# Hybrid decoder block on eight cores: three attention value units ahead of the key units, and a triangular inversion spread over seven beats

## The chip, the cores and the metric

One Trainium2 chip. The program runs on all eight NeuronCores, each computing 256 of the 2048 output rows from the whole sequence before them; no data passes between cores. The metric is the device time in microseconds of the slowest core.

## What is computed

One layer `x + RMSNorm_post(Mixer(RMSNorm_pre(x)))`, with x of 2048 x 1024 in float32. A projection of the normalised input feeds three mixers: a gated DeltaNet (branch A), differential attention with ALiBi (B), and a short gated convolution (C). The parts that matter here:

```python
qkv = silu(causal_dwconv(qkv_pre, conv_w))         # A: keys and values of all 2048 rows
lower = where(strict, (k_beta @ k.T) * decay, 0)   # per head and chunk: a Gram matrix with decays
sol = triangular_solve(lower + eye, [v_beta, k_beta * exp(g)])
state = state * g_last + k_dec.T @ v_new           # a scan over the chunks
p = softmax(q k^T + alibi); out = (p[0] - lam * p[1]) @ v     # B: needs keys and values of all rows
```

The reference scans chunks of 64 rows; the kernel takes 16 chunks of 128 rows.

## The kernel before

Every engine runs an order written out by hand, and semaphores tie the orders together. VectorE and GpSimd do elementwise work, ScalarE activations and copies, TensorE matmuls; SyncE's queue (SP) issues most transfers and ScalarE's queue the stores of projected rows. A wait anywhere in an order holds up all that is written behind it on that engine.

**Units and beats.** `FULL` (L64) lists 16 units of 128 projected columns: k0 to k3 and v0 to v3 of branch A, then K0 to K3 and V0 to V3 of the attention. A block is a unit times 512 rows (`rb` 0 to 3): 24 matmuls of 128x128 by 512 columns, since each float32 product is made of three (`mm3`). The weight of a unit is loaded (`load_wide`, SP), its high part copied by ScalarE (`wide_high`), its low part subtracted by GpSimd (`wide_low`), and TensorE's `full_block` waits for that. The last eight units, four blocks each, are the 32 beats, `BEATS[n]`, n = 0 to 31. In beat n TensorE computes the block, VectorE (`take_block`) brings it out of PSUM, and ScalarE (`beat_block`) stores it. A value block goes straight to `stage`, from there to `v_saved`: one store of 256 KB. A key block goes to `raw`, ScalarE copies its high part into `stage` and stores it, GpSimd subtracts (`staged` to `k_low`), and ScalarE stores the low part one beat later (`beat_low`): two stores of 256 KB, one more ScalarE and one more GpSimd instruction. So beats 0 to 15 are key beats and 16 to 31 value beats (`K_BEATS` is 16).

**Chunks in the beats.** With c = n - 2, beats 2 to 17 also carry the chunks: SP's `load_gram` brings the keys of a chunk (`kT`) and a row of decays (`dec`), GpSimd adds a mask, TensorE transposes the keys and forms the Gram matrix, ScalarE copies the transposed keys (`ktok_a`) and forms the decays, VectorE multiplies (`chunk_low`, chunk n - 4 in beat n), and SP stores `ktok_all` and `low_all`. TensorE's Gram of beat n waits for `chunk_low` of beat n on VectorE, which stands behind everything of beat n - 1 on that engine.

**Inversions in the beats.** VectorE inverts the 32x32 diagonal blocks of eight chunks at a time, row by row from 1 to 31: `inverse_rows`, two or four small instructions a row, wider with each row. `INV_FROM, INV_BEATS = (13, 20), (6, 8)`: the first inversion is in beats 13 to 18, the second in 20 to 27. `inverse_groups` deals the rows out; with six groups they are 1-12, 13-18, 19-23, 24-26, 27-29, 30-31; with seven 1-10, 11-17, 18-21, 22-24, 25-27, 28-29, 30-31; with eight the last is 31 alone. SP loads the blocks (`load_blocks`: four issues, L683), ScalarE transposes the finished inverse into `inv_prod` (`invert_turn`), and SP stores both forms (`store_inverse`, L688 and L691). `inverse_start` of the second inversion waits for both stores of the first. SP's order in one beat is:

```python
for n, (u, rb) in enumerate(BEATS):
    if rb == 0 and u + 1 < len(FULL): load_wide(WIDE.index(u + 1))
    ...                                    # load_gram, load_blocks(0), store_ktok, store_low
    if c == TILES + 2: load_own(0); load_own(1)
    if n == INV_FROM[0] + INV_BEATS[0]: store_inverse(0)
    if c - 2 == TILES - 1: load_blocks(1)  # n == 19; waits for inv_done of the first inversion
    if n == INV_FROM[1] + INV_BEATS[1]: store_inverse(1)
```

**The end of the beats.** The last 260 input columns are copied to `xo_hi` (ScalarE, over `raw[0]`) and `xo_lo` (VectorE, over `inv_prod`, so in beat 31 and after both stores of the second inversion). TensorE's next work, the own blocks, waits for both.

## Time and profile before

| | |
|---|---|
| median of 3 runs | 882.32 us (880.84 to 885.07) |
| the profiled execution | 883.97 us |
| its spans, core 0 to core 7 | 874.7, 867.5, 875.3, 866.5, 875.6, 880.0, 872.7, 882.1 us |
| TensorE (PE) busy on core 7 | 824.2 us, 93% |
| VectorE (DVE), ScalarE (ACT), GpSimd (POOL) | 500.9, 354.0, 384.0 us |

A span runs from a core's first instruction to its last, and the profile is of the slowest core, core 7. Times in a timeline are from the start of the span. A busy TensorE is not one at its peak, since its matmuls overlap. An "x2" row merges instructions, from the first start to the last end.

### The profile page before, as it was taken

To read this page: it belongs to the slowest core of one execution; us is meant where nothing else is said; L and a number is where in the kernel's file an instruction comes from. 1 tells how busy PE (TensorE), PEld (TensorE's weight loads), DVE (VectorE), ACT (ScalarE), POOL (GpSimd) and SP (SyncE) were. 2 spreads that over 40 slices of the span, in tenths; PEclk is the share of its full clock that TensorE was granted. 3 is DMA by queue.
4 is the path that set the end of the run, shared out by engine and by line. 5 is a ranking of instruction groups with operands and counts; after the bars stand their busy time and mean duration, and the time that the engine had idled before them with its cause. 6 is when DMAs were issued, how large, how long until landed. Compare 5 with 4: busy or idle time off the path is not lost.

```text
span 882.1 us, 13733 instructions; the slowest of 8 cores (866.5 to 882.1 us)
## 1 busy us (share of the span) xinstructions
PE 824.2 (93%) x5193; PEld 720.2 (82%) x5193; DVE 500.9 (57%) x936; ACT 354.0 (40%) x676; POOL 384.0 (44%) x226
## 2 busy tenths in 40 slices
PE   4999999999998979999999999999995899999887
PEld 2677888888887867878889999998994799989785
DVE  4883958566221289398723345546324756554792
ACT  5761213111565544201141434144324565656641
POOL 3781210220443433012367756666545666534740
PEclk9999999999999989999999999999997999999899
DMA  7421321124798976733796678666688676619931
GB/s 205 156 96 48 120 72 72 72 78 114 179 239 207 250 213 178 157 117 107 193 253 200 170 199 220 177 162 192 189 190 256 198 162 177 194 38 271 308 131 48
DMA packets 113905, 145.71 MB, mean 165 GB/s; under 512 B 32240, under 2 KB 80560, under 8 KB 110384
## 3 DMA queue, kind: packets, MB, share of 16 engines
q1 hardware_dynamic: 105120, 121.73, 50.6%
q10 hardware_dynamic: 8720, 23.11, 8.2%
q8 instruction: 42, 0.69, 0.4%
q14 instruction: 23, 0.19, 0.1%
HBM read 108.08 MB, written 36.73 MB: 164 GB/s over the span
## 4 chain that ended last, share of the span: by engine, by line
PE 67%; DMA 12%; DVE 10%; SPq 4%; issue 3%; ACT 2%; POOL 1%; DVEq 0%; ACTq 0%; POOLq 0%
PE bank L975 16%; PE bank L976 15%; PE bank L977 15%; PE bank L981 8%; DMA low_all<-dec 4%; DMA w_slot<-w_own 3%; PE bank L1222 2%; DVE inv_prod L1756 2%; PE bank L1257 2%; DMA Ts<-diag 2%; PE bank L1015 2%; PE bank L1243 2%; SPq L683 1%; DVE inv_Tt L1944 1%; DVE s_buf L1759 1%
## 5 line engine op out<-in xcount | busy, mean ns | idle before, releaser
L856 POOL TENSOR_TENSOR w_r<-w_slot,w_r 128x1024 fp32r<-128x1024 f32 x68 | 179.2, 2635 | 228.1 <-ACT w_r L1353 225.2
L975 PE MATMUL bank<-xT_hi,w_r 128*128 128x512 f32 x512 | 206.3, 403 | 14.0 <-DVE xT_lo L1759 11.2
L977 PE MATMUL bank<-xT_hi,w_r 128*128 128x512 f32 x512 | 201.7, 394 | 0.0
L976 PE MATMUL bank<-xT_lo,w_r 128*128 128x512 f32 x512 | 201.6, 394 | 0.0
L975 PE MATMUL bank<-xo_hi,w_r 128*128 128x256 f32 (+1 forms) x448 | 131.7, 294 | 12.3 <-POOL w_r L856 10.9
L1353 ACT ACTIVATE w_r<-w_slot 128x1024 fp32r<-128x1024 f32 (+1 forms) x74 | 74.7, 1029 | 168.7 <-DMA w_slot<-w_full 84.2
L975 PEld LDWEIGHTS bank<-xT_hi,w_r 128*128 128x128 f32 x512 | 97.8, 191 | 37.7 <-DVE xT_lo L1759 13.0
L976 PE MATMUL bank<-xo_lo,w_r 128*128 128x256 f32 (+1 forms) x448 | 126.6, 283 | 0.0
L977 PE MATMUL bank<-xo_hi,w_r 128*128 128x256 f32 (+1 forms) x448 | 126.3, 282 | 0.0
L977 PEld LDWEIGHTS bank<-xT_hi,w_r 128*128 128x128 f32 x512 | 97.4, 190 | 21.0
L976 PEld LDWEIGHTS bank<-xT_lo,w_r 128*128 128x128 f32 x512 | 97.7, 191 | 20.6 <-issue 1.0
L975 PEld LDWEIGHTS bank<-xo_hi,w_r 128*128 128x128 f32 x448 | 85.1, 190 | 15.0 <-POOL w_r L856 11.5
L976 PEld LDWEIGHTS bank<-xo_lo,w_r 128*128 128x128 f32 x448 | 85.2, 190 | 0.8 <-issue 0.5
L977 PEld LDWEIGHTS bank<-xo_hi,w_r 128*128 128x128 f32 x448 | 85.1, 190 | 0.0
L1759 DVE SCALAR_TENSOR_TENSOR stage<-raw,vec,stage 128x2048 f32<-128x2048 f32 x24 | 64.6, 2693 | 0.9
L856 POOL TENSOR_TENSOR raw<-raw,stage 128x512 fp32r<-128x512 f32 x16 | 17.8, 1114 | 83.9 <-ACT stage L1353 83.9
L2122 DVE CUSTOM_DVE_ANT_0 s_buf<-bank,alibi 128x512 f32<-128x512 f32 x64 | 40.0, 669 | 18.8 <-PE bank L1222 18.5
L856 POOL TENSOR_TENSOR pairM<-low,consts 128x512 f32<-128x512 f32 x16 | 20.5, 1284 | 69.0 <-DMA ktok<-ktok_all 69.0
L1756 DVE TENSOR_TENSOR state<-state_d,bank 128x512 f32<-128x512 f32 x15 | 10.3, 687 | 69.9 <-PE bank L981 69.9
L1756 DVE TENSOR_TENSOR inv_prod<-inv_Tt,inv_L 128x2 f32<-128x2 f32 (+45 forms) x122 | 45.1, 409 | 7.9 <-DMA inv_L<-low_all 7.8
L1756 DVE TENSOR_TENSOR raw<-bank,rs_pre 128x512 f32<-128x512 f32 x36 | 24.0, 686 | 42.6 <-PE bank L977 37.2
L856 POOL TENSOR_TENSOR wb_lo<-wb_raw,wb_hi 128x512 fp32r<-128x512 f32 x24 | 36.9, 1568 | 19.2 <-ACT wb_hi L1353 19.2
(214 smaller groups left out, 1498.2 us busy)
## 6 DMA issues: line engine op xcount, KB each, us to landing
w_slot<-w_own SPq DMA_DIRECT2D x56, 512.0 KB, 5.0
kv_saved<-stage ACTq DMA_DIRECT2D x8, 1024.0 KB, 3.9
k_in<-k_parts SPq DMA_DIRECT2D x8, 1024.0 KB, 12.1
w_slot<-w_full SPq DMA_DIRECT2D x14, 512.0 KB, 4.9
stage<-x_pieces SPq DMA_DIRECT2D x6, 1024.0 KB, 5.3
wb_raw<-w_branch SPq DMA_DIRECT2D x24, 256.0 KB, 6.0
kT<-kv_saved SPq DMA_DIRECT2D x16, 256.0 KB, 5.9
dec<-cum_rows SPq DMA_DIRECT2D x16, 256.0 KB, 6.1
```

Source lines behind the costliest of these rows:

```text
L856: return pool.tensor_tensor(out_, a, b, op)
L975: pe.matmul(dst, lhs[0], rhs[0], start=first, stop=False)
L976: pe.matmul(dst, lhs[0], rhs[1], start=False, stop=False)
L977: return pe.matmul(dst, lhs[1], rhs[0], start=False, stop=last)
L981: last = pe.matmul(dst[:, h * P:(h + 1) * P], lhs[:, h, :], rhs[:, h, :], start=True, stop=True)
L1015: last = pe.matmul(bank[AB_BANK + rb][0:4 * H, :], w_ab[:, k, :], x[:, k, rb * R:(rb + 1) * R], start=start, stop=stop)
L1222: last = pe.matmul(bank[n % SCORE_BANKS][:, 0:w], q_in[:, h, m, part, t * P:(t + 1) * P].bitcast(F32R), k_in[h % 2][:, m, g * R:g * R + w] ...
L1243: last = pe.transpose(dst[:, k * P:(k + 1) * P], s_buf[j % 2][:, 0, at:at + P], ident)
L1353: return act.activation(out_, in_, func, **kw)
L1756: return dve.tensor_tensor(out_, a, b, op)
L1759: return dve.scalar_tensor_tensor(out_, a, s, b, op0, op1)
L2122: dve.tensor_tensor_reduce(s_buf[p][:, m, g * R:g * R + w], bank[n % SCORE_BANKS][:, 0:w], alibi[:, t, g * R:g * R + w], 1.0, -3e38, ALU.a ...
```

## The change

V0, V1 and V2 move ahead of K0 to K3; V3 stays last. Beats 0 to 11 are then value beats, 12 to 27 key beats, 28 to 31 value beats. `K_BEATS` becomes the list of key beats, and the counters of `staged` and `k_low` go by the place in it. The copy to `xo_hi` moves from beat 18 to beat 30. The first inversion has seven groups, in beats 13 to 19, the second is in beats 21 to 28. `load_blocks(1)` stays in beat 19; `store_inverse(0)` moves from 19 to 20, so it now comes behind `load_blocks(1)`, `load_wide` of the unit of beat 24, and `load_own(0)` and `load_own(1)`.

```diff
-        + [("K", h, COL_ATT + BW + h * P) for h in range(H)] + [("V", h, COL_ATT + 2 * BW + h * P) for h in range(H)])
+        + [("V", h, COL_ATT + 2 * BW + h * P) for h in range(H - 1)] + [("K", h, COL_ATT + BW + h * P) for h in range(H)]
+        + [("V", H - 1, COL_ATT + 2 * BW + (H - 1) * P)])
-BEAT_UNIT = [kind for kind, _, _ in FULL].index("K")
+BEAT_UNIT = [kind for kind, _, _ in FULL].index("V")
+K_BEATS = [n for n, (u, _) in enumerate(BEATS) if FULL[u][0] == "K"]
-INV_FROM, INV_BEATS = (13, 20), (6, 8)
+INV_FROM, INV_BEATS = (13, 21), (7, 8)
-                if n < K_BEATS:
+                if n in K_BEATS:
-                    pool.wait_ge(staged, len(CONVS) + n + 1)
+                    pool.wait_ge(staged, len(CONVS) + K_BEATS.index(n) + 1)
-                    act.wait_ge(staged, len(CONVS) + n + 1)
+                    act.wait_ge(staged, len(CONVS) + K_BEATS.index(n) + 1)
-                act.wait_ge(k_low, n + 1)
+                act.wait_ge(k_low, K_BEATS.index(n) + 1)
-                if 0 <= n - 1 < K_BEATS:
+                if n - 1 in K_BEATS:
-                if n == K_BEATS + 2:
-                    for m in range(K_BEATS - RB, K_BEATS):
+                if n == K_BEATS[-1] + 3:
+                    for m in K_BEATS[-RB:]:
                         act.wait_ge(*block_stored(m))
                     f(xo_hi[:, :, :], xT_hi[:, :, SEQ - OWN_W:], ACT.Copy).then_inc(xo_done, 1)
-                    if kind == "K" and u > BEAT_UNIT:
+                    if kind == "K":
                         block_free(dve, BEATS.index((u, rb)))
```

## Rows read from the trace of the kernel before

**Rows 1.** The cores: span, mean granted TensorE clock.
```profile
core 7: 882.1 us, clock 0.982
```

**Rows 2.** PE timeline, core 7: start, us, instruction, idle before and releaser.
```profile
278.87 0.66 PE L1068 MATMUL bank<-consts,kT 128*128 128x128 f32 x4 [2.60 <-DMA kT<-kv_saved]
...
318.62 2.08 PE L981 MATMUL bank<-kT 128*128 128x128 f32 x8 [3.08 <-DVE dec L1756]
...
329.75 1.16 PE L981 MATMUL bank<-kT 128*128 128x128 f32 x8 [1.33 <-DVE dec L1756]
...
338.42 1.16 PE L981 MATMUL bank<-kT 128*128 128x128 f32 x8 [1.60 <-DVE dec L1756]
...
379.80 0.50 PE L975 MATMUL bank<-xT_hi,w_r 128*128 128x512 f32 x1 [0.74 <-POOL w_r L856]
```

**Rows 3.** A window: length, busy PE, PEld, DVE, ACT, POOL, PEclk, DMA share, GB/s.
```profile
280.00:290.00 10.00, 10.00 (x46) 8.38 (x46) 1.62 (x4) 6.59 (x27) 5.03 (x4) 0.83 0.88 246
```

**Rows 4.** DVE timeline of core 7, first inversion.
```profile
312.40 0.16 DVE L1756 TENSOR_TENSOR inv_prod<-inv_Tt,inv_L 128x1 f32<-128x1 f32 x1 [2.47 <-DMA inv_L<-low_all]
...
319.08 3.60 DVE L1756 TENSOR_TENSOR inv_prod<-inv_Tt,inv_L 128x91 f32<-128x91 f32 x2
...
357.22 1.20 DVE L1944 TENSOR_REDUCE inv_Tt<-inv_prod 128x16 f32<-128x496 f32 x2
```

**Rows 5.** DVE timeline of core 7, second inversion and the end of the beats.
```profile
368.70 0.91 DVE L1922 MEMSET inv_Tt<- 128x1024 f32 x1 [5.23 <-DMA diag<-inv_prod]
...
375.13 0.16 DVE L1756 TENSOR_TENSOR inv_prod<-inv_Tt,inv_L 128x1 f32<-128x1 f32 x1 [5.33 <-DMA inv_L<-low_all]
...
377.52 2.36 DVE L1756 TENSOR_TENSOR inv_prod<-inv_Tt,inv_L 128x28 f32<-128x28 f32 x2
...
382.04 0.35 DVE L1756 TENSOR_TENSOR inv_prod<-inv_Tt,inv_L 128x66 f32<-128x66 f32 x2
...
383.12 0.39 DVE L1756 TENSOR_TENSOR inv_prod<-inv_Tt,inv_L 128x91 f32<-128x91 f32 x2
...
387.37 0.56 DVE L1756 TENSOR_TENSOR inv_prod<-inv_Tt,inv_L 128x162 f32<-128x162 f32 x2
...
392.17 0.72 DVE L1756 TENSOR_TENSOR inv_prod<-inv_Tt,inv_L 128x242 f32<-128x242 f32 x2
...
399.01 1.76 DVE L1756 TENSOR_TENSOR inv_prod<-inv_Tt,inv_L 128x338 f32<-128x338 f32 x2
...
411.65 1.20 DVE L1944 TENSOR_REDUCE inv_Tt<-inv_prod 128x16 f32<-128x496 f32 x2
...
418.22 0.69 DVE L1756 TENSOR_TENSOR stage<-bank,rs_pre 128x512 f32<-128x512 f32 x1 [3.83 <-PE bank L977]
420.14 2.08 DVE L1972 CAST xo_lo<-xT_lo 128x2080 fp32r<-128x2080 f32 x1 [1.23 <-DMA diag<-inv_prod]
423.66 0.69 DVE L1756 TENSOR_TENSOR stage<-bank,rs_own 128x512 f32<-128x512 f32 x1 [1.44 <-PE bank L977]
```

**Rows 6.** SP queue timeline of core 7: start, us the issues took.
```profile
299.47 7.15 SPq L683 DMA_DIRECT2D inv_L<-low_all  x3
...
360.68 0.53 SPq L691 DMA_DIRECT2D diag<-inv_prod  x1
362.64 7.27 SPq L683 DMA_DIRECT2D inv_L<-low_all  x4
369.95 0.83 SPq L577 DMA_DIRECT2D w_slot<-w_full  x1
370.83 0.90 SPq L629 DMA_DIRECT2D w_slot<-w_own  x2
```

**Rows 7.** Page: GpSimd's subtraction of a key block; busy, mean ns, idle before.
```profile
L856 POOL TENSOR_TENSOR raw<-raw,stage 128x512 fp32r<-128x512 f32 x16 | 17.8, 1114 | 83.9 <-ACT stage L1353 83.9
```

**Rows 8.** ACT and POOL timeline of core 7: the weight of beat 24.
```profile
376.23 1.06 ACT L1353 ACTIVATE w_r<-w_slot 128x1024 fp32r<-128x1024 f32 x1 [15.57 <-DMA w_slot<-w_full]
...
377.36 2.38 POOL L856 TENSOR_TENSOR w_r<-w_slot,w_r 128x1024 fp32r<-128x1024 f32 x1 [24.63 <-ACT w_r L1353]
```

More of the change, by code:

```diff
@@ L514, in build @@
         KEYS_U = [u for u, (kind, _, _) in enumerate(FULL) if kind == "k"]
-        KS = [u for u, (kind, _, _) in enumerate(FULL) if kind == "K"]
-        K_BEATS = RB * len(KS)
         def stage_free(e, u):
```

## Prediction, before the changed kernel was run

> **What bounds the kernel now.** I read the spans of the cores first: the slowest, core 7, took 882.1 us [rows 1], and the time to beat is its. TensorE is busy for 93% of it, so a gain must come out of a wait of TensorE or out of its clock. Then I read TensorE's timeline through the beats, which run from about 218 to 423.6 us on core 7. A beat costs 423.66 - 418.22 = 5.44 us without chunk work [rows 5] and about 1.4 us more with it, and between them stand five waits [rows 2]: 2.60 us in beat 9, for a chunk's keys; 3.08, 1.33 and 1.60 us in beats 14, 15 and 16, for VectorE's product of the chunk; 0.74 us ahead of beat 24, for GpSimd's part of the weight. After the first, the granted clock in the window is 0.83 of 2.4 GHz: part of it ran at 1.2 GHz, a loss of 0.17 x 10 = 1.7 us [rows 3]. Last I followed VectorE, SP and GpSimd from beat 13 to 31, because the change moves their work there [rows 4 to 8]. What to see: the second inversion fills VectorE from 375.13 to 412.85 us, its stored result releases the copy to `xo_lo` at 420.14, that ends at 422.22, and TensorE finishes beat 31 at about 423.6 [rows 5]. The cover at the end of the beats is 1.4 us.
>
> **Beats 0 to 17: what the change gives.** Twelve beats write 256 KB less each, and shed one ScalarE copy and one 1.11 us GpSimd subtraction [rows 7]; those two had idle time around them and are worth nothing there. The transfers are not: the wait in beat 9 ends with a load that SP issues only once earlier stores have landed and freed their tiles. A chunk beat of before moves some 1.66 MB (keys, decays, two stores of chunk data, a quarter of a weight, two key stores), and the change takes 15% off. I take the 2.60 us and the 1.7 us of clock as gone: 4.3 us. Bounds: 0 and 4.3.
>
> The first inversion's groups shrink; I price its rows by the starts of the same rows in the second inversion, of which [rows 5] shows the ones that matter most. Group one loses rows 11 and 12: 383.12 - 382.04 = 1.08 us [rows 5]. Its start waited 2.47 us for its load [rows 4], which SP issues after stores that should land earlier now; I take 1.2 of the 2.47 (bounds 0 and 2.47). Both come off the 3.08 us of beat 14: 2.3. Group two hardly changes in size (+0.15). Group three was rows 19 to 23 and becomes 18 to 21: 392.17 - 387.37 less 0.60 for the block taken in between is 4.20 us, against about 5.9; that covers the 1.60 us of beat 16. Together 2.3 - 0.15 + 1.6 = 3.7 us (bounds 2.5 and 5). In all beats 0 to 17 give 8.0 us.
>
> **Beats 18 to 31: what it costs.** All times here are on the clock of before; the 8.0 us slide everything forward alike. The first inversion ended at 358.42 [rows 4]. Its last two groups were 5.67 + 4.47 us in beats 17 and 18; by the same starts they become three of 4.97 + 3.90 + 4.47 in beats 17 to 19: +3.2. A chunk product and a block now stand ahead of the last group: +1.2. Three key subtractions of GpSimd run beside it, which I price below at 0.6 each of their 1.11: +1.9. It ends at 364.7. SP's `load_blocks(1)` waited for a store until 362.64 and now waits for this; its four issues take 7.27 us [rows 6], to 372.0. Then come the issues of the weight (0.83) and of two own weights (0.90), and only then the two stores of the first inverse (0.53 each): the last is issued at 374.2 instead of 360.68. It took 8.0 us to land then, until the memset at 368.70 [rows 5]; the second inversion's took 5.0. Now 1.5 MB of weights are ahead of it; I take 6.5 (bounds 5 and 8): 380.7. With the memset, the rows start at 381.8 instead of 375.13.
>
> The second inversion took 412.85 - 375.13 = 37.7 us with seven blocks in it. Two of its pairs are long for their size: 2.36 us at 377.52 where 0.28 would do, while GpSimd subtracts a weight for 2.38 us [rows 5, 8]; and 1.76 at 399.01 where 0.88 would do. That is 2.96 us lost to two GpSimd instructions of 4.8 us together, a share of 0.6, and 34.8 us without them. The first inversion shows the same: 3.60 us at 319.08 for what takes 0.39 [rows 4, 5]. Now seven key subtractions (7.8 us) join the two weights' (4.8): 12.6 us x 0.6 = 7.6 us. Bounds: 3.0, as before, and 12.6. So it ends at 381.8 + 34.8 + 7.6 = 424.2. From the end of the inverse to the end of `xo_lo` took 422.22 - 412.85 = 9.4 us (turn, store, landing, copy), and nothing of it gets shorter: 433.6 us, where TensorE was done at 423.6. **Cost: 10 us**, split over TensorE's own waits on the way, below. The copy to `xo_hi` in beat 30 follows the block of that beat and ends in time: nothing, while the chain above is later.
>
> TensorE does not reach beat 31 untouched either. The weight of beat 24 is issued at 372.0 instead of 369.95, lands 6.3 us later [rows 6, 8], and GpSimd now does the key block of beat 21 ahead of it: ScalarE 1.06 + 0.62, GpSimd 1.11 + 2.38 give 383.5, where TensorE wants it at 379.06. A wait of 4.4 us in place of 0.74. The weight of beat 28 stands behind the key subtraction of beat 25, which VectorE's late taking of that block delays: some 2 us. These two are a floor of 5.7 us under the cost even if the inversion were quick; otherwise they lie inside the 10 us. ScalarE's wait for that weight also holds the stores of beats 20 and 21 in its queue; VectorE needs their room four beats later, so no one waits.
>
> One rule bears on the 0.6. The Trainium skill (SBUF — State Buffer, Who interferes with whom) says that a VectorE instruction with two SBUF inputs and a GpSimd instruction that reads SBUF exclude each other, the later waiting for the whole of the earlier. The trace agrees at 377.52 (2.08 of 2.38 us lost) and less at 399.01 (0.88). Taken as the full price for every overlap it speaks against this change: it is the rival below with a share of 1.
>
> **Sum.** 882.1 [rows 1] - 8.0 + 10.0 = 884.1 us of span. The profiled execution's time was 883.97 us, 1.9 above its span, and 1.65 above the median of the runs; so the median should move to 882.3 + 2.0 = 884.3 us. The other cores gain less in beats 0 to 12 and lose the same, but start 2 us or more lower; I expect the slowest at this value all the same.
>
> **Rivals.**
> 1. Little is passed on between GpSimd and VectorE, because the subtractions fall where VectorE is in its other instructions or idle. Place: beat 15's group and the second inversion. For it: most instructions of both inversions show no loss. Against: 377.52 and 319.08. At a share of 0.2 the tail costs 7.6 x 2/3 = 5.1 us less, of which the floor leaves 4.2, and beat 15 gives 3.1 more of the 4.7 us that its two slow pairs lose (3.2 of it at 319.08): 884.3 - 7.3 = 877.0 us, faster. Below a share of about 0.25 the change is faster by over 0.5%.
> 2. The lighter queue does not help: the wait of beat 9 and the late start of the first inversion stay. For it: the chunk traffic itself is unchanged, and so is the 7 us that SP spends on four issues in beat 12 [rows 6]. Then 8.0 shrinks to 2.5: 889.8 us.
> 3. The full share of 1: 5.0 us more in the tail, 889.3 us.
> 4. The change does nothing: the stores end in time, the gains were not there: 882.3 us.
>
> **Chances.** Forecast (net within -4 to +4.4 us) 0.34, its own range 879 to 888; rival 1 0.30; rival 2 0.18; rival 3 0.14; rival 4 0.04. I call 0.5% (4.4 us) what a measurement of this kernel can tell from no change. Faster 0.30; same 0.34 + 0.04 = 0.38; slower 0.32. The range reaches from just below rival 1 to some way past rivals 2 and 3: 875 to 893 us.
>
> **What the profile after would show.** Beat 9 without a wait for keys, and no lower clock near it. Waits in beats 14 to 16 of about 1, up to 3 and 0 us instead of 3.08, 1.33, 1.60. The second inversion's first row, measured from the end of beat 19, 6.7 us later than before. Waits of TensorE of about 4 us ahead of beat 24, 2 ahead of beat 28 and 3 at the first own block, the last released by `xo_lo`. Wrong it would be if the stores of the first inverse land before SP's weights, if key subtractions leave VectorE's pairs at their plain length, or if TensorE enters the own blocks without a wait.

## The result: slower by about one per cent

The changed kernel took 892.68 us in the median of 6 runs (887.49 to 984.96), the kernel before 881.58 in 6 runs beside it. The ratio is 1.0106, with a 95% interval of 1.0062 to 1.0150. Two of the six runs were disturbed on one die and are not in the ratio. By the ratio the change costs 9.3 us, where 2.0 were forecast. The time stayed inside the range of 875 to 893 us, at its upper end, but outside 879 to 888, which the prediction gave for its own forecast: that was a change too small to measure.

The profiled execution took 887.49 us. All cores but core 5 (880.0 before) became slower:

The cores of the kernel after: span, mean granted TensorE clock.
```profile
core 0: 885.7 us, clock 0.985
...
core 5: 878.7 us, clock 0.983
...
core 7: 883.6 us, clock 0.986
```

Core 7, the slowest before [rows 1], lost 1.5 us, and core 0 lost 11.0 (from 874.7). So a single core misleads here, and from here on some numbers are means over the eight cores of one profiled execution: the start of the first own block went from 421.2 us to 427.3, and what follows it took 453.1 before and 454.1 after. In the profiled pair 6.1 us of the loss are made before the own blocks and 1.0 behind them. A mean over the cores is still one execution: the mean span of the changed kernel was 881.3, 881.4, 882.5 and 887.7 us in the four runs of the ratio, and 881.4 is the profiled one. Rows below are of core 7, to stand beside those of before.

TensorE's waits through the beats, kernel after, core 7 (answers to [rows 2]).
```profile
310.64 1.16 PE L981 MATMUL bank<-kT 128*128 128x128 f32 x8 [0.25 <-DVE dec L1756]
321.32 1.16 PE L981 MATMUL bank<-kT 128*128 128x128 f32 x8 [3.60 <-DVE dec L1756]
...
378.05 0.80 PE L975 MATMUL bank<-xT_hi,w_r 128*128 128x512 f32 x1 [7.23 <-POOL w_r L856]
...
405.00 0.50 PE L975 MATMUL bank<-xT_hi,w_r 128*128 128x512 f32 x1 [2.16 <-POOL w_r L856]
430.01 0.39 PE L975 MATMUL bank<-xo_hi,w_r 128*128 128x260 f32 x1 [2.96 <-DVE xo_lo L1972]
```

The wait for keys of beat 9 is gone, and so are those of beats 14 (0.25 us left) and 16. Beat 15's has grown to 3.60. Then come three waits that before had no counterpart of any size (0.74 us ahead of beat 24 [rows 2]): 7.23 us ahead of beat 24, 2.16 ahead of beat 28 and 2.96 at the first own block.

Windows of core 7, kernel after: length, busy PE, PEld, DVE, ACT, POOL, PEclk, DMA share, GB/s (the second answers to [rows 3]).
```profile
226.00:300.00 74.00, 74.00 (x393) 62.93 (x392) 17.45 (x42) 38.67 (x165) 16.32 (x11) 1.00 0.83 211
280.00:290.00 10.00, 10.00 (x54) 8.47 (x54) 2.67 (x6) 4.14 (x17) 4.92 (x3) 1.00 0.79 198
...
360.00:365.00 5.00, 5.00 (x24) 4.14 (x23) 0.67 (x1) 0.00 (x0) 0.00 (x0) 1.00 1.24 107
365.00:370.00 5.00, 5.00 (x24) 4.14 (x23) 0.00 (x0) 0.00 (x0) 0.00 (x0) 1.00 1.23 71
```

The same stretch of core 7 in the kernel before:
```profile
226.00:300.00 74.00, 71.40 (x368) 60.27 (x367) 16.48 (x39) 40.31 (x159) 32.73 (x26) 0.98 0.93 224
```

From 226 to 300 us TensorE now never stops and runs at the full clock (2.4 GHz), with the transfer engines at a share of 0.83 in place of 0.93. The last two windows after show what goes wrong later: the transfer engines are busy throughout (a share of 1.24 and 1.23) and yet move only 107 and 71 GB/s. VectorE does nothing in most of these ten microseconds. It waits:

VectorE, kernel after, core 7: first inversion, second inversion, end of the beats (answers to [rows 4, 5]).
```profile
312.51 3.45 DVE L1756 TENSOR_TENSOR inv_prod<-inv_Tt,inv_L 128x72 f32<-128x72 f32 x2
...
354.83 1.20 DVE L1944 TENSOR_REDUCE inv_Tt<-inv_prod 128x16 f32<-128x496 f32 x2
...
379.14 0.91 DVE L1922 MEMSET inv_Tt<- 128x1024 f32 x1 [18.48 <-DMA diag<-inv_prod]
...
380.34 0.16 DVE L1756 TENSOR_TENSOR inv_prod<-inv_Tt,inv_L 128x1 f32<-128x1 f32 x1
...
385.69 1.15 DVE L1756 TENSOR_TENSOR inv_prod<-inv_Tt,inv_L 128x72 f32<-128x72 f32 x2
...
391.28 1.03 DVE L1756 TENSOR_TENSOR inv_prod<-inv_Tt,inv_L 128x162 f32<-128x162 f32 x2
...
395.39 1.37 DVE L1756 TENSOR_TENSOR inv_prod<-inv_Tt,inv_L 128x231 f32<-128x231 f32 x2
...
401.94 3.34 DVE L1756 TENSOR_TENSOR inv_prod<-inv_Tt,inv_L 128x325 f32<-128x325 f32 x2
...
418.48 1.21 DVE L1944 TENSOR_REDUCE inv_Tt<-inv_prod 128x16 f32<-128x496 f32 x2
...
428.71 1.24 DVE L1972 CAST xo_lo<-xT_lo 128x2080 fp32r<-128x2080 f32 x1 [6.37 <-DMA diag<-inv_prod]
```

SP's queue, kernel after, core 7 (answers to [rows 6]).
```profile
356.18 3.51 SPq L683 DMA_DIRECT2D inv_L<-low_all  x4
359.74 1.06 SPq L577 DMA_DIRECT2D w_slot<-w_full  x1
360.84 0.94 SPq L629 DMA_DIRECT2D w_slot<-w_own  x2
361.83 0.73 SPq L688 DMA_DIRECT2D diag<-inv_Tt  x1
362.60 0.78 SPq L691 DMA_DIRECT2D diag<-inv_prod  x1
```

The two fit together. The first inversion ends at 356.03, the last store of its result is issued at 362.60, and it has landed only when VectorE's memset starts, at 379.14: 16.5 us, where it took 8.0 before. What the transfer engines carried meanwhile stands in the view of the queues. Queue q1 carries SP's transfers and q10 ScalarE's, here the stores of key blocks.

Transfer queues, kernel after, core 7, 360 to 365 us: packets, MB, share of 16 engines.
```profile
q10 hardware_dynamic: 213, 0.40, 106.1%
q1 hardware_dynamic: 1065, 0.13, 18.1%
```

The key stores and SP's small rows are slow together: a pair of key stores issued at 358.82 and 359.19 us took 9.3 and 12.3 us to land, where 3.5 is usual in this kernel. The weight of beat 24 suffers likewise:

ScalarE, kernel after, core 7 (answers to [rows 8]).
```profile
372.95 1.06 ACT L1353 ACTIVATE w_r<-w_slot 128x1024 fp32r<-128x1024 f32 x1 [14.16 <-DMA w_slot<-w_full]
...
396.72 1.06 ACT L1353 ACTIVATE w_r<-w_slot 128x1024 fp32r<-128x1024 f32 x1 [1.67 <-POOL raw L856]
```

GpSimd, kernel after, core 7.
```profile
374.61 1.09 POOL L856 TENSOR_TENSOR raw<-raw,stage 128x512 fp32r<-128x512 f32 x1 [14.65 <-ACT stage L1353]
375.65 2.34 POOL L856 TENSOR_TENSOR w_r<-w_slot,w_r 128x1024 fp32r<-128x1024 f32 x1
...
401.30 1.09 POOL L856 TENSOR_TENSOR raw<-raw,stage 128x512 fp32r<-128x512 f32 x1 [5.09 <-ACT stage L1353]
402.35 2.59 POOL L856 TENSOR_TENSOR w_r<-w_slot,w_r 128x1024 fp32r<-128x1024 f32 x1
```

It is issued at 359.74 and has landed at 372.95. Behind it stand ScalarE's copy, the key subtraction of beat 21 (374.61) and the weight's own subtraction (375.65). The weight of beat 28 was ready for GpSimd at 397.8, when ScalarE had copied it, but the key subtraction of beat 25 stands ahead of it, and that one waits, through ScalarE's copy, for a block which VectorE took in the midst of its inversion (so it starts only at 401.30).

### The profile page after: what moved, and what is told of

Read it like the earlier page. It is cut to its first block, busy times and chain, and to the rows that moved or that the text cites. A ratio compares the mean times of both kernels' runs of the same rounds, so it can differ in the third digit from the quotient of the medians.

```text
span 885.7 us, 13730 instructions; the slowest of 8 cores (876.0 to 885.7 us)
## 1 busy us (share of the span) xinstructions
PE 822.4 (93%) x5193; PEld 717.8 (81%) x5193; DVE 511.8 (58%) x936; ACT 354.6 (40%) x676; POOL 385.3 (44%) x226
## 4 chain that ended last, share of the span: by engine, by line
PE 66%; DMA 14%; DVE 10%; SPq 4%; ACT 3%; issue 2%; POOL 1%; POOLq 0%; DVEq 0%; ACTq 0%
PE bank L975 15%; PE bank L976 15%; PE bank L977 15%; PE bank L981 8%; DMA low_all<-dec 3%; DMA w_slot<-w_own 3%; DVE inv_prod L1756 3%; DMA diag<-inv_prod 2%; DVE s_buf L1759 2%; PE bank L1222 2%; DMA wb_raw<-w_branch 2%; PE bank L1257 2%; PE bank L1015 2%; PE bank L1243 2%; DVE inv_Tt L1944 1%
## 5 line engine op out<-in xcount | busy, mean ns | idle before, releaser
L856 POOL TENSOR_TENSOR w_r<-w_slot,w_r 128x1024 fp32r<-128x1024 f32 x68 | 176.6, 2597 | 200.0 <-ACT w_r L1353 197.2
L975 PEld LDWEIGHTS bank<-xT_hi,w_r 128*128 128x128 f32 x512 | 97.9, 191 | 45.9 <-DVE xT_lo L1759 12.3
L1759 DVE SCALAR_TENSOR_TENSOR stage<-raw,vec,stage 128x2048 f32<-128x2048 f32 x24 | 68.7, 2861 | 0.9
L1756 DVE TENSOR_TENSOR state<-state_d,bank 128x512 f32<-128x512 f32 x15 | 10.3, 688 | 68.9 <-PE bank L981 68.9
L1759 DVE SCALAR_TENSOR_TENSOR xT_lo<-stage,vec,xT_hi 128x512 fp32r<-128x512 f32 x32 | 42.5, 1383 | 3.8 <-ACT xT_hi L1353 3.8
```

Source lines behind the costliest of these rows:

```text
L856: return pool.tensor_tensor(out_, a, b, op)
L975: pe.matmul(dst, lhs[0], rhs[0], start=first, stop=False)
L1756: return dve.tensor_tensor(out_, a, b, op)
L1759: return dve.scalar_tensor_tensor(out_, a, s, b, op0, op1)
```

## The experiments

Twelve kernels were run, each edited from the changed kernel unless it says otherwise and timed in 5 rounds against the kernel before. Five causes were open at the start: the new order of units; the longer and later first inversion; the stores of its result behind the loads; the subtractions beside VectorE; and the late weights. In the table, "own" is the start of the first own block, "row 1" that of the second inversion, "weights" TensorE's waits for the weights of beats 24 and 28, "own wait" its wait at the first own block, "rest" all that follows; us, means over eight cores of one profiled execution.

One caution goes with the columns "row 1" and "own". The kernels after and e3 to e7 share their code up to beat 16, and yet TensorE comes to the last chunk, in beat 17, at 336.1 us in the first and at 337.9 to 341.1 in the others. A difference of some microseconds in these columns can be there before an edit acts. The distance between two events of one execution is firmer.

| kernel | ratio (95%) | row 1 | own | own - row 1 | weights | own wait | rest |
|---|---|---|---|---|---|---|---|
| before | 1 | 371.2 | 421.2 | 49.9 | 0.2 | 0 | 453.1 |
| after | 1.0106 (1.0062 to 1.0150) | 378.4 | 427.3 | 48.9 | 9.0 | 0.8 | 454.1 |
| e1 units alone | 1.0079 (1.0042 to 1.0117) | 372.4 | 426.9 | 54.5 | 7.4 | 0 | 453.1 |
| e2 spread alone | 1.0058 (1.0021 to 1.0095) | 378.9 | 425.0 | 46.0 | 0.1 | 5.8 | 458.2 |
| e3 store first | 1.0092 (1.0056 to 1.0128) | 373.5 | 425.7 | 52.2 | 7.4 | 0.1 | 455.1 |
| e4 no subtraction | 1.0104 (1.0076 to 1.0132) | 380.0 | 427.6 | 47.6 | 6.0 | 3.2 | 454.3 |
| e5 weight first | 1.0142 (1.0118 to 1.0166) | 383.7 | 432.7 | 49.0 | 12.0 | 0.2 | 454.8 |
| e6 weight, stores first | 1.0089 (1.0061 to 1.0116) | 378.8 | 427.9 | 49.1 | 6.4 | 0.1 | 454.7 |
| e7 e6 and turn elsewhere | 1.0075 (1.0049 to 1.0101) | 375.8 | 424.9 | 49.1 | 6.0 | 0.1 | 453.7 |
| e8 e1 and weight first | 1.0125 (1.0079 to 1.0171) | 375.5 | 429.8 | 54.3 | 11.5 | 0 | 454.5 |
| e9 weights ahead | 1.0137 (1.0092 to 1.0183) | 379.7 | 429.2 | 49.4 | 3.9 | 8.2 | 456.6 |
| e10 e9 and turn elsewhere | 1.0102 (1.0063 to 1.0140) | 379.1 | 427.4 | 48.3 | 1.8 | 7.9 | 457.0 |
| e11 all mends | 1.0036 (1.0013 to 1.0059) | 373.6 | 422.0 | 48.4 | 0 | 7.0 | 454.7 |
| e12 old order, all mends | 1.0001 (0.9973 to 1.0030) | 370.8 | 419.3 | 48.5 | 0 | 0 | 454.3 |

### One part of the change at a time

**e1_units_alone**: the new order of units, the inversions as before.
```diff
-INV_FROM, INV_BEATS = (13, 21), (7, 8)
+INV_FROM, INV_BEATS = (13, 20), (6, 8)
```


> The new order of units with the inversions of before, (13, 20) and (6, 8), so that the stores of the first inverse are again ahead of the second load of blocks and of three weights in SP's order. Theory 1 (SP's order makes the loss: the stores land 15 us after their issue because the block loads and 1.5 MB of weights are ahead of them): the relief of beats 0 to 12 stays, the second inversion starts within 2 us of before on the clock of the beats, the own blocks start 6 to 9 us earlier than in the changed kernel; time 876 to 882 us, ratio to before 0.993 to 1.0. Theory 2 (key work of GpSimd and ScalarE beside the second inversion makes the loss): the loss stays, ratio 1.005 or more. Theory 3 (one beat more for the first inversion makes it): like theory 1, but the waits of beats 14 to 16 come back by 2 to 3 us.

**e2_spread_alone**: the old order of units, the inversions as after.
```diff
-        + [("V", h, COL_ATT + 2 * BW + h * P) for h in range(H - 1)] + [("K", h, COL_ATT + BW + h * P) for h in range(H)]
-        + [("V", H - 1, COL_ATT + 2 * BW + (H - 1) * P)])
+        + [("K", h, COL_ATT + BW + h * P) for h in range(H)] + [("V", h, COL_ATT + 2 * BW + h * P) for h in range(H)])
```


> The old order of units, keys first, with the inversions of the change, (13, 21) and (7, 8), and so with the stores of the first inverse behind the block loads and the weights. Theory 1: the second inversion starts 6 us or more late on the clock of the beats, the wait for keys in beats 8 to 12 is there as before, TensorE waits ahead of beat 24 and at the first own block; time 886 to 893 us, ratio 1.005 to 1.013. Theory 2: the key subtractions are over by beat 15, so no loss: ratio 0.995 to 1.0.

Each part alone made the kernel slower, by 0.8 and 0.6%, and both together by 1.1%. They lose in different places. With the units alone the second inversion starts nearly as early as before (372.4 against 371.2), yet the own blocks start 54.5 us behind its first row, and TensorE has one wait of 5.8 to 9.4 us on the way, for the weight of beat 24. So theory 1 of e1, by which SP's order makes the loss, fell, and the loss stayed as its theory 2 said. With the spread alone there is hardly a wait for a weight (0.1 us). The inversion starts 7.7 us later, and TensorE meets that at the very end:

TensorE at the first own block, e2, core 0.
```profile
428.37 0.58 PE L975 MATMUL bank<-xo_hi,w_r 128*128 128x260 f32 x1 [7.81 <-DVE xo_lo L1972]
```

After that wait its matmuls are slow (0.58 us where the kernel after shows 0.39): the granted clock of this core is 0.50 from 425 to 430 us and 0.69 from 430 to 435. The rest of the program took 458.2 us in place of 453.1. The ratio and this wait are as theory 1 of e2 said; the wait that it expected ahead of beat 24 is not there.

The two parts also show what delays the stores of the first inverse. The table gives the time from issue to landing, of the slowest of the four block loads and of the slower of the two stores (us, means over the cores):

| kernel | blocks of beats 18 to 20 | stores in SP's queue | block loads | stores |
|---|---|---|---|---|
| before | values | ahead of the loads | 7.1 | 6.5 |
| e2 units as before | values | behind | 6.0 | 9.6 |
| e1 units as after | keys | ahead | 11.0 | 6.5 |
| after | keys | behind | 10.9 | 13.7 |

The place in the queue costs the stores 3.1 us with value blocks and 7.2 with key blocks, and the new order of units costs the loads 4 to 5 us wherever the stores stand. In e2 the same small rows do not fill the engines:

Transfer queues, e2, core 7, 355 to 365 us.
```profile
q1 hardware_dynamic: 2597, 0.52, 25.4%
q10 hardware_dynamic: 270, 0.50, 14.2%
```

So the small rows alone do not make the stores late. It takes their place behind the loads and the beats with key blocks together. That the second part is the key stores fits the rows of 360 to 365 us above, but no run took those stores out.

### The stores, the subtractions and the weight

**e3_store_first**: the stores of the first inverse ahead of the block loads, as before.
```diff
-                if n == INV_FROM[0] + INV_BEATS[0]:
+                if n == INV_FROM[0] + INV_BEATS[0] - 1:
                     store_inverse(0)
```


> The changed kernel with the stores of the first inverse issued in beat 19, ahead of the second block loads; nothing else moves. Theory 1: the rows of the second inversion start at 371 to 374 us instead of 379.8, the own blocks at 421 to 424 instead of 428.7 to 430; what is left of the loss is the wait ahead of beat 24 (its weight is issued still later, 7 us of wait stay); time 880 to 886 us, ratio 0.998 to 1.004. Theory 2: rows start earlier but the end of the second inversion gains less than half of that, ratio over 1.006.

The stores no longer stand behind the loads and land in 5.7 us. From the end of the first inverse to row 1 it is 15.1 us in place of 22.5 (means), and the second inversion starts 4.9 us earlier (373.5). Only 1.6 of it reach the own blocks, and the ratio hardly moves, as theory 2 said and against the 0.998 to 1.004 of theory 1: the weight of beat 24 is now the one that stands behind the block loads (issued 367.88 on core 0), and TensorE waits 7.4 us for it, all in one place.

**e4_no_subtraction**: GpSimd's key subtraction takes one column in beats 17 to 27, so most of the low parts of those key blocks are left out.
```diff
+                    if n >= 17:
+                        part, high = part[:, 0:1], high[:, 0:1]
```


> The changed kernel with GpSimd's key subtraction of beats 17 to 27 cut to one column (the low parts of these keys are left wrong; all transfers stay). Theory 2: the second inversion ends 4 us or more earlier than in the changed kernel, ratio to before under 1.005. Theory 1: the second inversion gets 2 to 3 us shorter (39.4 to about 37), its start does not move, TensorE's wait ahead of beat 24 loses 1 us; ratio 1.006 to 1.010.

VectorE's rows, e4, core 7.
```profile
383.19 0.38 DVE L1758 TENSOR_TENSOR inv_prod<-inv_Tt,inv_L 128x72 f32<-128x72 f32 x2
...
388.00 0.56 DVE L1758 TENSOR_TENSOR inv_prod<-inv_Tt,inv_L 128x162 f32<-128x162 f32 x2
...
391.62 0.68 DVE L1758 TENSOR_TENSOR inv_prod<-inv_Tt,inv_L 128x231 f32<-128x231 f32 x2
...
397.48 2.65 DVE L1758 TENSOR_TENSOR inv_prod<-inv_Tt,inv_L 128x325 f32<-128x325 f32 x2
```

The three pairs that took 1.15, 1.03 and 1.37 us are down to 0.38, 0.56 and 0.68, and the fourth, beside a weight's subtraction, stays long. So the long pairs are GpSimd's doing, shown in both directions. The inversion shrinks from 39.4 to 36.6 us (means). But the ratio is 1.0104, just above the range of theory 1 and far from that of theory 2. Of the 2.8 us saved 1.6 go into a later end of `xo_lo`, which here ends 11.0 us behind the last row in place of 9.4 (means), and row 1 is 1.6 us later. The collisions are real, and taking them away did not take the cost away.

**e5_weight_first**: the weight of beat 24 is loaded in beat 19 ahead of the block loads. **e6_weight_stores_first** adds the edit of e3. **e8_units_weight_first** is e5's edit on e1.
```diff
-                if rb == 0 and u + 1 < len(FULL):
+                if rb == 0 and u + 1 < len(FULL) and n != 20:
                     load_wide(WIDE.index(u + 1))
+                if n == 19:
+                    load_wide(WIDE.index(u + 2))
```


> The changed kernel with the load of beat 24's weight issued in beat 19, ahead of the second block loads. Theory 4 (the gain of the early beats moves TensorE up to transfers that do not move up: beat 24's weight waits some 12 us in the DMA queue behind the small packets of the block loads, and the stores of the first inverse behind both): TensorE's wait of 6 to 7 us ahead of beat 24 goes, but the second inversion still starts at 377 to 380 us, so the wait goes over to the first own block, 6 us or more there, released by xo_lo; own blocks start within 2 us of the changed kernel's 423 to 430; ratio to before 1.006 to 1.012. If the weight's wait alone set the end (theory 5), the own blocks start 5 us or more earlier and the ratio is under 1.004.

> As the run with the weight first, and the stores of the first inverse also ahead of the block loads, in beat 19. Theory 4: no wait ahead of beat 24, the second inversion's rows start at 370 to 373, it ends near 411, xo_lo near 421; the own blocks start at 419 to 422 after a wait of 4 to 7 us for xo_lo; ratio 0.996 to 1.003. Theory 2 (key work of GpSimd beside the inversion) would keep the ratio at 1.006 or more.

> The new order of units with the inversions of before, (13, 20) and (6, 8), and the weight of beat 24 ahead of the second block loads. Theory 4: the wait of 6 to 9 us ahead of beat 24 that the order alone had goes; the second inversion starts at 371 to 376, TensorE waits 2 to 5 us for xo_lo instead; own blocks start 2 to 5 us earlier than with the order alone (mean 427); ratio 0.998 to 1.004 against 1.008.

TensorE's wait, e5, core 0.
```profile
399.95 0.80 PE L977 MATMUL bank<-xT_hi,w_r 128*128 128x512 f32 x1 [10.85 <-POOL w_r L858]
```

In e5 and e6 the wait ahead of beat 24 is gone, and it comes back ahead of beat 28: 12.0 us in e5, which has the highest ratio of the study (e9 and e8 are not clear of it), and 6.4 in e6. Part of e5's late row 1 is the caution above: it came to the last chunk 3.8 us later than the kernel after, before its edit acts. Theory 4, which expected the waits to go over to `xo_lo` at the first own block and e6 and e8 to come to about the time of before, missed in all three. e5 does tell that the weight of beat 24, now out of the way, was not what made the stores late: its distance from the end of the first inverse to row 1 is 23.2 us, against 22.5. In e8 the wait stays ahead of beat 24, and grows, though the weight is there in time:

GpSimd, e8, core 0.
```profile
381.44 1.09 POOL L858 TENSOR_TENSOR raw<-raw,stage 128x512 fp32r<-128x512 f32 x1 [21.39 <-ACT stage L1355]
382.49 2.34 POOL L858 TENSOR_TENSOR w_r<-w_slot,w_r 128x1024 fp32r<-128x1024 f32 x1
```

ScalarE copied the weight from 360.44 on, for 1.06 us. But GpSimd's part of it stands behind the key subtraction of beat 21, and with an inversion from beat 20 on VectorE takes that block only once the inversion's blocks have landed (first row at 376.28, block at 380.02). So e1's loss, too, is more than a late transfer. Together these runs turned the question round. Own minus row 1 is 49.0 and 49.1 us in e5 and e6, as it is 48.9 in the kernel after. In these three the end of the beats hangs on the first row of the second inversion, and not on what TensorE gains before it. The number alone is no proof: before has 49.9 and e12 48.5 without a wait of TensorE at the end, and in e1, e3 and e8 (54.5, 52.2, 54.3) TensorE waits once, ahead of beat 24, and then computes to the end. What ties the two events has to be read from the waits.

### What ties the end of the beats to the second inversion

**e7_turn_elsewhere**: e6, and the second inverse is turned into the tile of its own diagonal blocks, so that `xo_lo` waits for the last row alone and not for turn, store and landing (the store reads from that tile too, which is not shown).
```diff
-                f(inv_prod[:, :].rearrange("p (i c) -> p i c", c=SUB),
+                dst = inv_L[:, :, :] if b else inv_prod[:, :].rearrange("p (i c) -> p i c", c=SUB)
+                f(dst,
...
-                    dve.wait_ge(C["inv_st"], 64)
+                    dve.wait_ge(C["inv_step"], inv_ops[0])
```


> As the run before it, and the second inverse is transposed into the tile of its own input instead of the tile under xo_lo, so that xo_lo waits for the inversion's last row and no longer for the turn and the two stores. Theory 4: the tail from the last row to the end of xo_lo falls from 9.4 us to 2 to 3, TensorE enters the own blocks with a wait under 2 us, at 413 to 417 us; ratio 0.985 to 0.993, faster than both kernels.

Own minus row 1 stays at 49.1, and the ratio is 1.0075 where 0.985 to 0.993 was expected. The chain over the stores was cut, but in e6 already it held TensorE for only 0.1 us. `xo_lo` still ends 9.3 us behind the last row, because it now waits for `xo_hi`, and that for TensorE's block of beat 30:

ScalarE, e7, core 0.
```profile
418.31 1.95 ACT L1356 ACTIVATE xo_hi<-xT_hi 128x2080 fp32r<-128x2080 f32 x1 [1.59 <-DVE stage L1759]
```

What holds TensorE is another chain from the same first row:

TensorE, e7, core 0.
```profile
397.92 0.80 PE L978 MATMUL bank<-xT_hi,w_r 128*128 128x512 f32 x1 [6.62 <-POOL w_r L859]
```

GpSimd, e7, core 0.
```profile
394.22 1.09 POOL L859 TENSOR_TENSOR raw<-raw,stage 128x512 fp32r<-128x512 f32 x1 [5.08 <-ACT stage L1356]
395.27 2.60 POOL L859 TENSOR_TENSOR w_r<-w_slot,w_r 128x1024 fp32r<-128x1024 f32 x1
```

**e9_weights_ahead** takes away this second chain and leaves the first; **e10_ahead_and_turn** takes away both. The first pair of lines is GpSimd's order, the second ScalarE's; e10 adds the edit of e7's turn.
```diff
+                if rb == (0 if u == len(FULL) - 2 else 1) and u + 1 < len(FULL):
+                    wide_low(WIDE.index(u + 1))
                 if n in K_BEATS:
...
-                if rb == 1 and u + 1 < len(FULL):
-                    wide_low(WIDE.index(u + 1))
...
-                if rb == 1 and BEAT_UNIT < u < len(FULL) - 1:
+                if rb == (0 if u == len(FULL) - 2 else 1) and BEAT_UNIT < u < len(FULL) - 1:
                     wide_high(WIDE.index(u + 1))
```


> The changed kernel with GpSimd's subtraction of a weight (w_r) ahead of the key subtraction of its beat, and with ScalarE's and GpSimd's part of the weight of beat 28 one beat earlier (beat 24, not 25). Theory A (one chain sets the end of the beats: the weight of beat 28 behind GpSimd's key subtraction): the wait of TensorE ahead of beat 28 goes (2 to 3 us), the one ahead of beat 24 falls by GpSimd's 1 to 1.6 us, and the own blocks start 3 to 4 us earlier, at about 45 us after the first row of the second inversion; ratio 1.003 to 1.007. Theory B (two chains of equal length from the second inversion's first row: this one, and inversion plus 9.4 us to xo_lo): the waits for weights go, but the wait for xo_lo at the first own block grows from 0.8 to 3 to 6 us, and the own blocks still start about 48.7 us after that first row; ratio 1.006 to 1.011.

> e9_weights_ahead with the second inverse turned into a tile of its own for its diagonal blocks, so that xo_lo stands behind the inversion's last row alone and not behind the turn, its store and their landing. Theory B: with both chains cut, the own blocks start 42 to 45 us after the second inversion's first row in place of 49, at 421 to 424 us in the mean over the cores; ratio 0.998 to 1.004. Theory A: no more than e9_weights_ahead gave. A third theory (GpSimd and VectorE share the port, and what is moved is only given back by slower rows) expects the inversion to become longer than 41 us and the own blocks to start at 426 or later.

e9 speaks for theory B in kind: the wait of beat 28 is gone, the waits for weights fall from 9.0 to 3.9 us, and the wait for `xo_lo` grows from 0.8 to 8.2, more than the 3 to 6 expected. Own stays 49.4 us behind row 1. The one long wait then costs clock too (0.50 and 0.60 from 420 to 430 us on core 0; rest 456.6), and the ratio of 1.0137 lies above the range that either theory gave. Theory A, that the weight alone sets the end, fell.

e10 refutes theory B as it was put. With both chains cut, the own blocks should have started 42 to 45 us behind row 1, and it was 48.3. The third theory expected the own blocks at 426 or later, and they start at 427.4, but by another way than it says: the inversion took 39.2 us, not over 41. There was a third chain:

VectorE, e10, core 0.
```profile
418.18 3.14 DVE L1973 CAST xo_lo<-xT_lo 128x2080 fp32r<-128x2080 f32 x1 [4.40 <-ACT xo_hi L1354]
```

`xo_lo` also waits for `xo_hi`, and ScalarE's copy to it, moved by the change from beat 18 to beat 30, stands behind the turn of the second inverse. The next kernel shows the chain whole.

**e11_all**: the changed kernel with the mends of e6, e7 and e9 together. **e12_old_order_all**: the same mends on the kernel before, with its order of units and its inversions; `xo_hi` stays in beat 18.

> The changed kernel with all three: the weight of beat 24 made in beat 19 ahead of the loads of the diagonal blocks and the stores of the diagonal blocks ahead of the rest of the beat, the weights ahead of the key subtractions, and the second inverse turned into its own tile. Theory B: no wait of TensorE for a weight of 1 us or more is left and none for xo_lo; the own blocks start at 416 to 420 us (mean over the cores), the early gain of the value units then reaches the end; ratio 0.990 to 0.998. If TensorE's time after the first own block grows in its place (over 455 us against 453), the clock has taken it back, and the ratio stays at 1.000 to 1.004.

> The kernel before (its order of units and its inversions in five beats) with the same mends as e11_all. It tells what the new order of units is worth once the chains at the second inversion are out of the way. If the order is worth its 4 to 8 us of removed waits, this kernel stays at 0.996 to 1.001 and lies 0.4 to 0.8 per cent above e11_all; if the mends alone carry the gain, it is as fast as e11_all or faster.

ScalarE, e11, core 7.
```profile
411.84 2.11 ACT L1356 ACTIVATE inv_L<-inv_Tt 128x1024 f32<-128x1024 f32 x1 [6.42 <-DMA v_saved<-stage]
...
413.86 1.99 ACT L1356 ACTIVATE w_r<-w_slot 128x1024 fp32r<-128x1024 f32 x2
415.75 1.92 ACT L1356 ACTIVATE xo_hi<-xT_hi 128x2080 fp32r<-128x2080 f32 x1
```

VectorE, e11, core 7.
```profile
417.77 3.13 DVE L1975 CAST xo_lo<-xT_lo 128x2080 fp32r<-128x2080 f32 x1 [4.50 <-ACT xo_hi L1356]
```

TensorE, e11, core 7.
```profile
420.96 0.59 PE L978 MATMUL bank<-xo_hi,w_r 128*128 128x260 f32 x1 [7.21 <-DVE xo_lo L1975]
```

Windows, e11, core 7 (PEclk is the third number from the end).
```profile
415.00:420.00 5.00, 0.00 (x0) 0.00 (x0) 2.23 (x1) 2.67 (x2) 4.67 (x2) 0.73 1.01 325
420.00:425.00 5.00, 4.04 (x21) 4.04 (x22) 4.15 (x4) 1.06 (x1) 2.35 (x3) 0.58 0.31 100
```

From the last row at 411.74 on: turn 2.11, two own weights 1.99, `xo_hi` 1.92, `xo_lo` 3.13. With the gaps that is 9.2 us, as long as the chain by the stores (9.4). TensorE stands for 7.21 us, and is granted 0.73 and then 0.58 of its clock around the wait. e11's ratio of 1.0036 is the best of the new order, outside the 0.990 to 0.998 that was expected, and it does not beat the kernel before. Its waits for weights are gone as expected. But the first alternative in its expectation, no wait for `xo_lo`, was wrong, and the second has the ratio (1.000 to 1.004) for another reason: what TensorE's own time grew by, 1.6 us, is little beside the 7.0 us of wait.

e12 is as fast as the kernel before, and e11 lies 0.35% above it, where it was expected 0.4 to 0.8% below. The two differ in the whole change: the order of units, the inversions, and the place of `xo_hi`. Without its wait e11's TensorE would have entered the own blocks at 422.0 - 7.0 = 415.0 us, and e12's did at 419.3: the change as a whole gives 4.3 us in the beats and gives back 7.0 at their end. What the order gives with all mends and the inversions of before was not run. No kernel of this study beats the kernel before. The one that might, e11 with `xo_hi` copied ahead of the turn and of the two own weights, was not tried.

## Why the prediction was right in part, and where it failed

**Beats 0 to 17: right in the sum on core 7, too high as a rule.** 8.0 us were predicted, and core 7 ended beat 23 at 378.05 - 7.23 = 370.82 where it was 379.80 - 0.74 = 379.06 [rows 2]: 8.2 us. The mean over the cores, by the same reckoning, is about 7.0. On this core beat 9 gave its 2.60 us and its clock as said. But part of that is luck. Before, only cores 5 and 7 wait more than 1 us for keys in beat 9. The kernels e3 to e7, with the code of the kernel after up to beat 16, show such waits again (1.15 to 3.69 us) on one or two of their cores each. They come to the last chunk 2.2 to 5.4 us earlier than before in the mean, where the profiled kernel after shows 7.2. So rival 2 is not ruled out as a part of the cost. The parts for beats 14 to 16 were less good. Beats 14 and 16 gave 2.8 and 1.6 us (predicted 2.3 and 1.6). Beat 15, put at -0.15, lost 2.3: its group still holds the pair of 3.45 us beside GpSimd, and one more of 1.24. Its loss was made up by a shorter stretch at a lower clock (0.83 in one window of ten microseconds, where before had 0.88 and 0.78 in two), which had no term in the sum.

**The end of the first inversion: right.** 364.7 less 8.0 is 356.7, and it was 356.03.

**The landing of its stores: the term that failed.** The last store was to be issued at 374.2 - 8.0 = 366.2 and to land in 6.5 us (bounds 5 and 8). It was issued 3.6 us earlier, since SP had issued nothing for 5 us and the four block loads took 3.51 us to issue, not the 7.27 of [rows 6]. But it took 16.5 us to land, twice the upper bound. From 360 to 370 us the transfer engines are busy at 107 and 71 GB/s, where they move 354 between 370 and 375. I had taken the time from a store that stood ahead of the loads, with value blocks beside it, and added weights. One weight taken out of the way in e5 changed little (12.7 us against 13.7 in the mean). The stores' own time rose from 6.5 to 13.7 us in the mean over the cores: by 3.1 us from their place behind the loads alone (e2), and by the rest only with the new order of units, in which key blocks are stored at the same time. The prediction had the key blocks in GpSimd's and VectorE's sums and not in that of the transfers. So the rows of the second inversion start at 380.34 where 373.8 was predicted. The four loads are 128 KB each in rows of 128 bytes. The Trainium skill (DMA: Bandwidth & Descriptors, Specifications) puts the smallest transfer at full rate at 512 bytes. The two windows agree in that 1944 of their 2230 packets were under 512 bytes; that such rows fill the engines is not so in e2, where 2110 of them went by at a share of 0.40 in ten microseconds. The weight of beat 24 hit the same queue: 13.2 us to land in place of 6.3, and a wait of 7.23 in place of 4.4.

**The collisions: the right mechanism, nearly the right size.** The inversion took 39.35 us on core 7 where 42.4 was predicted. Less the 34.8 of its plain length that is 4.55 us, and the long pairs account for it: those at 385.69, 391.28, 395.39 and 401.94 exceed their plain lengths by 0.8, 0.5, 0.7 and 2.5. GpSimd was busy beside it for 9.6 us: six key subtractions and one weight, not seven and two, because it started late. The share is 4.55 / 9.6 = 0.47, against 0.6. Rival 3 fell, and rival 1 would have needed 0.25. e4 shows cause and effect. The Trainium skill (SBUF — State Buffer, Who interferes with whom) has VectorE and GpSimd shut each other out for whole instructions. As an upper bound that holds here, and it names the cast too: `xo_lo` takes 1.24 us alone (kernel after, core 7) and 3.13 in e11, beside GpSimd's subtractions of two weights.

**From the end of the inverse to `xo_lo`: 9.4 us predicted.** On core 7 it was 10.3 us, in the mean 9.4. The copy to `xo_hi` was put at nothing "while the chain above is later", and on core 7 that is what it was: its copy, from 423.71 to 425.65 us, ended 3 us before the stores landed. On cores 2, 4 and 5 it was the copy that `xo_lo` waited for last, at a cost to TensorE of 0.35 us at most. The cover was thin, and the prediction did not price what it costs once it is gone. e10 and e11 did: with the stores out of the way, `xo_lo` still ended 9.1 and 9.2 us behind the last row.

**The waits on the way: right in place, too low in size.** About 4, 2 and 3 us were predicted ahead of beat 24, ahead of beat 28 and at the own block, and core 7 shows 7.23, 2.16 and 2.96. The sum gave these waits no price in clock. Behind the first, core 7 was granted 0.50 from 375 to 380 us and 0.61 from 380 to 385, and from beat 24 to the own blocks TensorE took 46.8 us without its waits, against 43.7 before. The loss in clock lies inside the delay that the inversion sets, so it is not added to it. The own blocks of core 7 start 6.5 us later than before; 2.0 were forecast. Measured against the forecast, the wait for the stores cost 7.2 us more and the tail 0.9, and the inversion took 3.1 less and the end of the first one came 0.7 earlier: 4.3 us too late in all. A miss in the opposite direction hid part of the first one.

**The slowest core: wrong.** I reckoned the cost from core 7 and expected the other cores to stay below it. Before, the other cores entered the own blocks at 415.9 to 425.2 us; after, all enter at 423.2 to 430.0. The spread has shrunk from 9.3 to 6.8 us, and the whole field has moved up. Core 7 was spared in the profiled execution, since its rest fell from 458.6 to 453.6 us; the mean of the rest rose by 1.0. What makes the rest of one core differ by some microseconds from another's stays open.

## What to carry to other kernels

When a chain of work is as long as the work that hides it, ask which event that chain hangs on, and measure everything from there: own minus row 1 stood between 48.3 and 49.4 us in the kernel after and in six mended ones, and gains made before that event were given back. Check by the waits that the chain is what holds the end, since the kernel before shows 49.9 us without it. Where a mend moves a wait instead of removing it, look for a second and a third chain from the same event before mending more, and price each term that costs nothing by the cover that hides it. And for a transfer on which something waits, look at what stands before it in its queue and at what the other queue moves at the same time, and take the price from a place where both are there.

## What the runs showed of the hardware

- A store of 512 KB took 6.5 us to land when it was issued ahead of four loads of 128 KB in rows of 128 bytes. Behind them it took 9.6 us with value blocks stored at the same time (e2) and 13.7 with key blocks (after), each the slower of two stores in the mean over the cores.
- In that last case the transfer engines of core 7 were at a share of 1.24 and moved 71 to 107 GB/s for ten microseconds, and a pair of key stores of 256 KB took 9.3 and 12.3 us to land.
- The same four block loads took SP 3.51 us to issue when it had issued nothing for 5 us, and 7.27 [rows 6] to 14.18 us (e8, core 0) when two stores of 512 KB had just been issued.
- Over the second inversion VectorE's pairs lost 0.47 of the time of the GpSimd subtractions beside them, and one pair lost 2.5 us; with the key subtraction cut to one column three of the four long pairs ran at their plain length.
- A wait of TensorE of 6 to 7 us went with a granted clock of 0.57 to 0.75 in windows of five microseconds (e11, cores 0 and 7). In the kernels with a mean wait of 5.8 to 8.2 us at the first own block the rest took 454.7 to 458.2 us, in the others 453.1 to 455.1.
